# A hybrid GLA and sparse-attention block on eight cores: a plain load for the first weight block, another order of the weight stream, lower parts written in place, and a ring of 11 slots

### What is the reference?

```python
h = rms_norm(x, g_mix[l])
z = h @ w_in[l]
gq, gk, gv, gr, glr, nq, nkv, ngate, mgate = jnp.split(z, split_points, axis=-1)
o_gla = gla_mixer(gq, gk, gv, gr, glr, w_gla_gate[l], b_gla_gate[l], g_gla_out[l])
o_nsa = nsa_mixer(nq, nkv, ngate, pe_cmp_k[l], w_cmp_k1[l], w_cmp_k2[l],
                  pe_cmp_v[l], w_cmp_v1[l], w_cmp_v2[l])
gate_a, gate_b = jnp.split(jax.nn.sigmoid(mgate), 2, axis=-1)
merged = gate_a * (o_gla @ w_proj_gla[l]) + gate_b * (o_nsa @ w_proj_nsa[l])
x = x + merged @ w_out[l]
h = rms_norm(x, g_ffn[l])
x = x + (jax.nn.silu(h @ w_ffn_gate[l]) * (h @ w_ffn_up[l])) @ w_ffn_down[l]
return rms_norm(x, g_final)
```

### What does the change do?

- The first block is loaded by a plain DMA that ScalarE issues, on every core, instead of a gather. On the queue of SyncE the first quarter of the tokens (`x_T`) goes ahead of the parameters and row numbers, and the other three quarters follow as soon as the first block has landed; `own_rows` comes behind them.
- The ring has 11 slots from the start, 13 once `gv1` is done and 15 once the compression's last block is done (before: 8, 10); the double buffers become 9 (before: 8). The zeroes of the slots are spread over VectorE, ScalarE and GpSimd.
- Own blocks begin at step 4 instead of step 0: 58 of the 86 lie in the steps 4 to 19, 16 in the steps 20 to 27, 12 in the last four.
- The lower parts are written back into the slot of their block instead of into `w_lo`, which is dropped. Room comes from there, from some tensors laid over each other and from the scratch of dynamic DMA, which is set to 2048 bytes, with the base of the tensors at 2176 instead of 16512.
- `token_sums`, `own_gains`, the folds and `roots_in` move by a step or so; four warm-up matmuls instead of five.

```diff
-SLOTS, EARLY, MORE = 8, 2, 6
-POOL_ZEROES, DVE_ZEROES = (1, 4, 6, 7), (0, 2, 3, 5)
+SLOTS, EARLY, LATE = 11, 2, 2
+SCRATCH = 2048
+DVE_ZEROES, ACT_ZEROES, POOL_ZEROES = (1, 2, 3), (4,), (5, 6, 7, 8, 9, 10)
...
-RAMP, OWN_STEPS = 6, 86
-WARM = 5
+BUSY, OWN_STEPS = 4, 86
+OWN_BUSY, OWN_CMP = 58, 16
+WARM = 4
...
 def own_of_step(s):
-    first, end = (min(i, RAMP) + (OWN_STEPS - RAMP) * max(i - RAMP, 0) // (STEPS - RAMP) for i in (s, s + 1))
-    return range(first, end)
+    def ahead(i):
+        if i <= CMP_FROM:
+            return OWN_BUSY * max(i - BUSY, 0) // (CMP_FROM - BUSY)
+        if i <= CMP_FROM + CMP_BLOCKS:
+            return OWN_BUSY + OWN_CMP * (i - CMP_FROM) // CMP_BLOCKS
+        last = STEPS - CMP_FROM - CMP_BLOCKS
+        return OWN_BUSY + OWN_CMP + (OWN_STEPS - OWN_BUSY - OWN_CMP) * (i - CMP_FROM - CMP_BLOCKS) // last
+    return range(ahead(s), ahead(s + 1))
...
-    free, held = deque((s, 0) for s in range(SLOTS)), [0] * (SLOTS + EARLY)
+    free, held = deque((s, 0) for s in range(SLOTS)), [0] * (SLOTS + EARLY + LATE)
...
             if done == LAST_BLOCK["gv1"]:
                 free.extend((SLOTS + i, done + 1) for i in range(EARLY))
+            if done == LAST_BLOCK["hidden"]:
+                free.extend((SLOTS + EARLY + i, done + 1) for i in range(LATE))
...
-        base = [16512]
+        base = [SCRATCH + 128]
...
-            sp.dma_start(row_index[:, :], rows).then_inc(S["rows_landed"], 16)
-            sp.dma_start(par[:, :], params).then_inc(S["par_landed"], 16)
...
             quarter(0)
-            wait_block(PLACE["kv", 0])
+            sp.dma_start(par[:, :], params).then_inc(S["par_landed"], 16)
+            sp.dma_start(row_index[:, :], rows).then_inc(S["rows_landed"], 16)
+            sp.wait_ge(S["first_landed"], 16)
+            for c in range(1, 4):
+                quarter(c)
             sp.dma_start(h_own_T[:, :, :], own_rows).then_inc(S["own_T_landed"], 16)
-            quarter(1)
-            wait_block(PLACE["kv", 1])
-            quarter(2)
-            quarter(3)
-            wait_block(PLACE["kv", 2])
...
+            act.dma_start(ring[0][:, :], wstream[0]).then_inc(S["first_landed"], 16)
...
-                    nc.vector.tensor_tensor(w_lo[half][:, :], part, f32(w_hi[half][:, :]), ALU.subtract).then_inc(
+                    nc.vector.tensor_tensor(lower_half(s, half), part, f32(w_hi[half][:, :]), ALU.subtract).then_inc(
                         S["lo_ready"], 1)
...
-    nc = bacc.Bacc("TRN2", target_bir_lowering=False, num_devices=CORES)
+    nc = bacc.Bacc("TRN2", target_bir_lowering=False, num_devices=CORES,
+                   dynamic_dma_scratch_size=SCRATCH)
```

More of the change, by code:

```diff
@@ L154 @@
 LAST_KV = PLACE["kv", STEPS - 1]
-SINGLES = LAST_KV + SLOTS + EARLY
+SINGLES = LAST_KV + SLOTS + EARLY + LATE
 SINGLES -= (len(ORDER) - SINGLES) % 2
 PAIRS = (len(ORDER) - SINGLES) // 2
-DOUBLE_SLOTS = (SLOTS + EARLY + MORE) // 2
+DOUBLE_OF = {**{slot: slot // 2 for slot in range(SLOTS)}, **{SLOTS + i: 6 + i // 2 for i in range(EARLY + LATE)}}
+LOWER_DOUBLE, DOUBLE_SLOTS = 8, 9
 def place_blocks():
-    free, held = deque((s, 0) for s in range(SLOTS)), [0] * (SLOTS + EARLY)
+    free, held = deque((s, 0) for s in range(SLOTS)), [0] * (SLOTS + EARLY + LATE)
     places, done = [], 0
@@ L182, in place_pairs @@
 def place_pairs():
-    freed = {(SLOTS + EARLY) // 2 + i: LAST_KV + 1 for i in range(MORE // 2)}
+    freed = {LOWER_DOUBLE: LAST_KV + 1, DOUBLE_OF[SLOTS - 1]: LAST_KV + 1}
     for n, (slot, _, _) in enumerate(PLACES):
-        freed[slot // 2] = max(freed.get(slot // 2, 0), n + 1)
+        d = DOUBLE_OF[slot]
+        freed[d] = max(freed.get(d, 0), n + 1)
     order, held, places = sorted(freed, key=lambda d: (freed[d], -d)), {d: 0 for d in freed}, []
@@ L234, in build @@
         ring = [at(f"ring{s}", (P, SB), R_RING + 8 * K * s) for s in range(SLOTS)]
[L236 to L240, removed]
+        R_W, R_LOWER, R_UPPER = region(8 * K), region(16 * K), region(16 * K)
+        h_hi, h_lo = at("h_hi", (P, KT, SEQ), R_UPPER, F32R), at("h_lo", (P, KT, SEQ), R_LOWER, F32R)
+        w_hi = [at(f"w_hi{i}", (P, SB // 2), R_W + 4 * K * i, F32R) for i in range(2)]
         R_OWN = region(4 * K)
@@ L264, in build @@
         hid_gate, diag = at("hid_gate", (P, CMP_HIDDEN), R_HID), at("diag", (P, NT, P), R_HID)
-        glr_T = sb("glr_T", P, SEQ)
         R_HID_T = region(K)
@@ L268, in build @@
         k_cmp_T = sb("k_cmp_T", P, NC4)
-        v_cmp = sb("v_cmp", NCMP, KV_HEADS, HD)
+        R_VC = region(2 * K)
+        v_cmp, glr_T = at("v_cmp", (NCMP, KV_HEADS, HD), R_VC), at("glr_T", (P, SEQ), R_VC)
+        chunk_keep = at("chunk_keep", (P, SEQ), R_VC + K)
         nmax = sb("nmax", P, 2, 3)
         coef = sb("coef", P, 2, 3)
-        chunk_keep = sb("chunk_keep", P, SEQ)
         R_X, R_GK, R_B, R_LOG, R_KSW = (region(s * K) for s in (16, 8, 8, 8, 8))
@@ L276, in build @@
         double = [at(f"double{i}", (P, 2 * SB), r) for i, r in enumerate(
-            [R_RING + 16 * K * d for d in range(SLOTS // 2)] + [R_GK, R_H, R_H + 16 * K, R_W])]
-        ring += [at(f"ring{SLOTS + i}", (P, SB), R_GK + 8 * K * i) for i in range(EARLY)]
+            [R_RING + 16 * K * d for d in range(6)] + [R_GK, R_X, R_LOWER])]
+        R_SLOTS = [R_RING + 8 * K * i for i in range(SLOTS)] + [r + 8 * K * i for r in (R_GK, R_X) for i in range(2)]
+        ring += [at(f"ring{s}", (P, SB), R_SLOTS[s]) for s in range(SLOTS, SLOTS + EARLY + LATE)]
+        ring_lo = [at(f"ring_lo{s}", (P, SB), r, F32R) for s, r in enumerate(R_SLOTS)]
         h_tok = at("h_tok", (P, NT, D), R_X)
@@ L295, in build @@
         vsw = at("vsw", (P, 2, NT, COL), R_LOG)
-        later = [R_X]
+        later = [R_UPPER]
         def late(name, *shape):
@@ L301, in late @@
             later[0] += 4 * int(np.prod(shape[1:]))
-            assert later[0] <= R_X + 16 * K
+            assert later[0] <= R_UPPER + 16 * K
             return at(name, shape, r)
@@ L317, in build @@
         y = at("y", (P, U, COL), R_KSW + 4 * K)
[L318 to L321, removed]
+        g_fin = at("g_fin", (P, U, COL), R_UPPER)
+        ffn_gate = at("ffn_gate", (P, COL), R_UPPER + 4 * K)
+        act_st = at("act_st", (P, COL), R_UPPER + 6 * K)
+        late_junk = at("late_junk", (P, COL), R_UPPER + 8 * K)
         banks = [ctx.enter_context(nc.psum_tensor(f"bank{n}", [P, COL], F32)) for n in range(8)]
@@ L326, in build @@
         tp = banks[6:8]
-        names = """const_landed rows_landed own_T_landed xT_landed0 xT_landed1 xT_landed2 xT_landed3 own_ready h_lo_ready xres_landed pool_zeroed dve_zeroed par_landed x_landed0 x_landed1 ws_landed gate_landed
+        names = """first_landed const_landed rows_landed own_T_landed xT_landed0 xT_landed1 xT_landed2 xT_landed3 own_ready h_lo_ready xres_landed pool_zeroed dve_zeroed act_zeroed par_landed x_landed0 x_landed1 ws_landed gate_landed
             masks_landed gains_landed w2_landed out_stored
@@ L336, in build @@
             merged_ready sumsq_ffn sigmoid_ready sumsq_out y_ready""".split()
-        S = {n: ctx.enter_context(nc.semaphore(n)) for n in names + [f"landed{s}" for s in range(SLOTS + EARLY)] + [
+        S = {n: ctx.enter_context(nc.semaphore(n)) for n in names + [f"landed{s}" for s in range(SLOTS + EARLY + LATE)] + [
             f"pair_landed{d}" for d in range(DOUBLE_SLOTS)]}
@@ L373, in f32, with lower_half, wait_landed @@
             return ap.bitcast(F32)
+        def lower_half(s, half):
+            slot = PLACES[PLACE["kv", s]][0]
+            return ring_lo[slot][:, half * SB // 2:(half + 1) * SB // 2]
+        def wait_landed(eng, n):
+            slot, held, _ = PLACES[n]
+            if n == 0:
+                eng.wait_ge(S["first_landed"], 16)
+            else:
+                eng.wait_ge(S[f"landed{slot}"], 16 * (held + (slot != 0)))
         def by_tile(t, u=0, f=4):
@@ L391, in _ @@
         def _(sp):
-            sp.dma_start(row_index[:, :], rows).then_inc(S["rows_landed"], 16)
-            sp.dma_start(par[:, :], params).then_inc(S["par_landed"], 16)
             def quarter(c):
                 sp.dma_start(x_T[:, 4 * c:4 * c + 4, :], x_rows[c]).then_inc(S[f"xT_landed{c}"], 16)
-            def wait_block(n):
-                slot, held, _ = PLACES[n]
-                sp.wait_ge(S[f"landed{slot}"], 16 * (held + 1))
             quarter(0)
-            wait_block(PLACE["kv", 0])
-            sp.dma_start(h_own_T[:, :, :], own_rows).then_inc(S["own_T_landed"], 16)
-            quarter(1)
-            wait_block(PLACE["kv", 1])
-            quarter(2)
-            quarter(3)
-            wait_block(PLACE["kv", 2])
+            sp.dma_start(par[:, :], params).then_inc(S["par_landed"], 16)
[3 more added lines that the diff above has]
+                quarter(c)
+            sp.dma_start(h_own_T[:, :, :], own_rows).then_inc(S["own_T_landed"], 16)
             sp.dma_start(const_first[:, :], consts[:, 0:FIRST]).then_inc(S["const_landed"], 16)
@@ L433, in zero @@
```

(48 more changed lines are left out.)

### What did one profiled run look like?

One profiled execution on the slowest core, in us unless ns is written; L12 is line 12 of the kernel. 1 busy time (PEld: TensorE's weight loads), 2 busy tenths in 40 slices (PEclk: granted clock), 3 DMA queues, 4 the chain that ended last, 5 costly groups with the idle time before them and its releaser, 6 DMA issues.

```text
span 855.7 us, 9534 instructions; the slowest of 8 cores (763.6 to 855.7 us)
## 1 busy us (share of the span) xinstructions
PE 767.2 (90%) x4158; PEld 392.6 (46%) x4158; DVE 203.5 (24%) x310; ACT 141.3 (17%) x212; POOL 240.9 (28%) x231
## 2 busy tenths in 40 slices
PE   6799999999999999999999999977777787877875
PEld 4677766776767655555344333222222222422221
DVE  5563574313351121331333011000000000000001
ACT  2532442111121122322242000200000000000000
POOL 8232344233243443452211222221221212211200
PEclk9899999999999999999999999999999999999999
DMA  8978799896889999999999999999999999999994
GB/s 290 409 293 341 299 348 360 335 371 252 321 308 372 406 407 413 388 412 419 425 434 426 401 429 431 431 430 431 430 430 431 431 430 430 430 431 432 429 431 169
DMA packets 34036, 331.29 MB, mean 387 GB/s; under 512 B 4037, under 2 KB 4165, under 8 KB 5706
## 3 DMA queue, kind: packets, MB, share of 16 engines
q0 software_dynamic: 31536, 322.98, 91.7%
q1 hardware_dynamic: 2458, 7.70, 2.5%
HBM read 330.13 MB, written 0.52 MB: 386 GB/s over the span
## 4 chain that ended last, share of the span: by engine, by line
PE 62%; DMA 34%; DVE 1%; issue 1%; ACT 1%; DVEq 0%; POOLq 0%; SPq 0%; ACTq 0%
DMA double<-wpairs,row_index 32%; PE bank L561 32%; PE bank L590 16%; PE bank L582 5%; PE bank L694 2%; PE bank L605 2%; DMA x_T<-x_rows 1%; PE bank L757 1%; PE bank L732 1%; DMA ring<-wstream,row_index 1%; PE bank L505 1%; PE bank L742 0%; PE bank L680 0%; PE bank L754 0%; PE bank L652 0%
## 5 line engine op out<-in xcount | busy, mean ns | idle before, releaser
L446 POOL DMA_INDIRECT ring<-wstream,row_index x130 | 144.4, 1111 | 240.8 <-PE bank L590 139.8
L561 PE MATMUL bank<-double,f_T 128*64 128x512 f32 (+1 forms) x768 | 162.1, 563 | 43.3 <-DMA double<-wpairs,row_index 43.3
L466 POOL DMA_INDIRECT double<-wpairs,row_index x89 | 88.1, 990 | 329.7 <-PE bank L561 313.0
L561 PE MATMUL bank<-ring,h_own_T 128*64 128x512 f32 x576 | 129.9, 597 | 1.6 <-DVE h_own_T L1219 1.6
L561 PEld LDWEIGHTS bank<-double,f_T 128*64 128x64 f32 x768 | 53.3, 136 | 147.5 <-issue 87.8
L590 PE MATMUL bank<-h_hi,w_hi 128*128 128x256 f32 x384 | 112.5, 293 | 7.5 <-DVE w_lo L1245 7.5
L1245 DVE TENSOR_TENSOR w_lo<-ring,w_hi 128x1024 fp32r<-128x1024 f32 x64 | 77.2, 1224 | 163.8 <-ACT w_hi L938 163.7
L590 PE MATMUL bank<-h_lo,w_hi 128*128 128x256 f32 x384 | 109.6, 285 | 0.0
L590 PE MATMUL bank<-h_hi,w_lo 128*128 128x256 f32 x384 | 109.5, 285 | 0.0
L938 ACT ACTIVATE w_hi<-ring 128x1024 fp32r<-128x1024 f32 x64 | 66.2, 1054 | 241.9 <-PE bank L590 144.5
L561 PE MATMUL bank<-double,act_T 128*64 128x512 f32 x352 | 82.1, 609 | 23.8 <-DMA double<-wpairs,row_index 23.7
(11 more groups left out here) (180 smaller groups left out, 530.4 us busy)
## 6 DMA issues: line engine op xcount, KB each, us to landing
ring<-wstream,row_index POOLq DMA_INDIRECT x130, 8.8
x_T<-x_rows SPq DMA_DIRECT2D x4, 512.0 KB, 11.0
h_tok<-x_all SPq DMA_DIRECT2D x2, 1024.0 KB, 9.7
double<-wpairs,row_index POOLq DMA_INDIRECT x89, 34.3
h_own_T<-own_rows SPq DMA_DIRECT2D x1, 512.0 KB, 8.7
ws<-wsmall SPq DMA_DIRECT2D x1, 512.0 KB, 13.3
w_gate_sb<-w_gate SPq DMA_DIRECT2D x1, 512.0 KB, 16.5
x_res<-x_own SPq DMA_DIRECT2D x1, 512.0 KB, 8.1
```

What stands on the lines that cost most here:

```text
L446: nc.gpsimd.indirect_dma_start(ring[PLACES[n][0]][:, :], None, stream_rows, bass.IndirectOffsetOnAxis(ap=row_index[:, 0:1], axis=0), eleme ...
L466: nc.gpsimd.indirect_dma_start(double[d][:, :], None, pair_rows, bass.IndirectOffsetOnAxis(ap=row_index[:, 0:1], axis=0), element_offset=m ...
L561: end = nc.tensor.matmul(acc_of(name)[j * T:(j + 1) * T, 0:width], stationary(name, k, j), w[:, i * width:(i + 1) * width], start=k == 0 a ...
```

### How fast was the old version?

| what | value |
|---|---|
| time, median of 3 runs | 857.56 us (857.46 to 865.05) |
| profiled execution, its span on the slowest core (core 5) | 855.7 us |
| TensorE (PE) busy | 767.2 us, 90% of the span |
| VectorE, ScalarE, GpSimd busy | 203.5, 141.3, 240.9 us |
| bytes moved, mean rate | 331.29 MB, 387 GB/s |
| chain that ended last | PE 62%, DMA 34% |

### What happened to the run time?

New time over old: 0.9908, so faster.

| what | before | after |
|---|---|---|
| time, median of 20 runs each | 857.63 us | 849.72 us |
| ratio of the times | | 0.9908, 95% interval 0.9887 to 0.9930 |
| span of the profiled execution, slowest core | 855.7 us | 846.9 us |
| PE busy; bytes moved; mean rate | 767.2 us; 331.29 MB; 387 GB/s | 764.8 us; 331.29 MB; 391 GB/s |
| four working cores, profiled execution | 854.8 to 855.7 us | 846.6 to 846.9 us |

The change gains 7.9 us. That is the way that was forecast, and a little over a quarter of the 27.6 us that were.

The account below looks back on a forecast made before the run. The prediction took TensorE to bound the first half and the DMA engines the second. From 857.6 us it took 24 for blocks landed early and 6 for the start, added 2 for stalls: 829.6, given as 830 us, range 809 to 853.

Parts of the forecast that it names:

- What bounds the halves: Whole kernel: TensorE bounds the first half, through the 32 shared blocks; the DMA engines bound the second, at 430 GB/s.
- the ring stands empty at 402 us: End of the shared blocks, kernel before: the 182 blocks arriving later are exactly the 182 still to be used.
- About 10 blocks landed and unused when the shared blocks end: End of the shared blocks, after the change: 11 slots, 15 late, leave about 10 blocks landed and unused.
- each of these blocks is worth 2.44 us, 24 us in all: End of the kernel: each block landed early saves 2.44 us at 430 GB/s, 24 us for about 10.
- the early start is worth 6 us, less 2 for stalls: Kernel start: plain first block and early quarters start the dense stretch sooner, gaining 6 us; some stalls return 2 us.
- The 0.09 for slower: Whole kernel: a chance of 0.09 that the change makes it slower, beside 0.80 faster and 0.11 within 1%.

### Why the prediction had the direction right and the size wrong

**Main cause of the measured gain.** The time falls by 7.9 us because the double buffers, which take the blocks behind the shared ones, hold 18 blocks instead of 16, and because TensorE gets through the shared part and the attention stage sooner. (The attention stage runs from the end of the last shared block, near 402 us, to the products with `pnsa`, near 470 us; the lead is the number of blocks that have landed and are not yet used.) From the end of the attention stage to the last wait for data it took 371.7 us before and 366.6 after, 5.1 us less, the price of two blocks (2 x 2.44 = 4.9 us). With the changed kernel cut back to 8 double buffers it took 371.7 us again, with 7 it took 375.1. The attention stage itself ends 3.7 us sooner (473.3 to 469.6 us). Together that is 8.8 us, the difference of the two profiled spans (855.7 and 846.9).

**What bounds the halves: right.** The prediction said that TensorE bounds the part up to the last shared block and the transfers the end. TensorE is busy in all of 200 to 350 us before and after, and in 650 to 750 us both kernels move 431 GB/s.

**That the ring stands empty at 402 us in the kernel before: the first step that failed.** The prediction counted 182 blocks as still to be used when the last shared block ends. It was 186, since the four own blocks of the last step come behind that block: TensorE takes 22 own blocks between 402.2 and 472.7 us, and 164 follow. By the bytes that were still to come, 6.8 of the 186 had landed. Taking the full 430 GB/s for all of the last 443 us added little to the error: the profile has 427 GB/s up to 472.7 us and 424 from there to the last landing.

**About 10 blocks landed and unused when the shared blocks end: near.** It was 11.2. But against the 6.8 of the kernel before that is 4.4 more and not 10, which at 2.44 us each would be 11 us and not 24.

**That each of these blocks is worth 2.44 us, 24 us in all: the second step that failed.** What the term stood for, less time behind the attention stage, measured 5.1 us. The prediction carried the lead across that stage as if the stage used blocks as fast as they come. There TensorE spends about half of each 7.55 us on the attention's scores, transposes and products (two own blocks at 1.77 us leave 4.0 of it) and frees two blocks, and the transfers bring two in 4.9 us. The lead refills anyway, from 6.8 to 13.4 blocks before the change, until the room is full; a larger lead only makes the transfers rest sooner (358 GB/s instead of 423 between 430 and 480 us). Two runs show it. The changed kernel with 8 double buffers had the larger lead at the last shared block (11.3 blocks against 6.8), and from the attention stage on it took the same 371.7 us as the kernel before. With the ring held at 11 single slots to the end, without the four that it gains later (13 and then 15 slots), the lead at the last shared block was 2.2 blocks less than after the change, the transfers did not rest between 430 and 480 us (428 GB/s), and the time was the same, 849.55 us against 849.72. With own blocks spread evenly instead of ahead of the compression it took 849.64 us. So neither the order nor the four later slots, taken back alone, show in the time; what counts is the room at the end of the attention stage, once it gets full.

Some lead is needed, though. The kernel before with nothing but a ninth double buffer, and for it the scratch of dynamic DMA at 2048 bytes, had 7.4 blocks after the last shared block, its transfers never rested between 430 and 480 us, and from the attention stage to the last wait for data it took 369.3 us, between 371.7 and 366.6; its time could not be told from that of the kernel before (ratio 0.998, interval 0.993 to 1.003). So part of what the two added blocks give rests on the longer ring or the order of the shared part, which of them is open: with the four later slots or the order undone alone, 9.0 and 10.4 blocks of lead were still enough.

**That the early start is worth 6 us, less 2 for stalls: near in size, by another way.** 3.7 us came through to the end of the attention stage. The 6 and the 2 were counted from no row, so that their difference fits is partly luck. The first shared block starts no sooner with the plain load: 13.83 us after, 13.44 before. It is the later ones that come sooner, the second at 23.87 instead of 28.20 us, and part of that is only the first own block, 1.9 us, which no longer stands between them. Counted in TensorE's time, the slowest core is busy for 43.2 of the first 60 us after the change and for 39.7 before, the warm-up left out, 3.5 us more, in both partly at a lower granted clock (after: 0.66 in 10 to 20 us and 0.83 in 20 to 30; before: 0.84 in 20 to 30 and 0.82 in 30 to 40). Which of the changes at the start brought this was not run apart. The gathers themselves start later, since the row numbers, behind the first quarter and the parameters on their queue, now land 7.5 us after their issue instead of 2.1. The first gather after the change, with its start, its length, the idle time before it and what ended that:

```profile
10.06 1.13 POOL L474 DMA_INDIRECT ring<-wstream,row_index  x1 [5.76 <-DMA row_index<-rows]
```

Before, it went out at 4.01 us. With the row numbers first on the queue again, everything else as changed, the time fell to 846.9 us, against 849.6 for the two kernels above, without the later slots and with the even spread, and the attention stage ended 2.7 us sooner. So what the start gains reaches the end in full.

**The 0.09 for slower: did not happen.** With the scratch of dynamic DMA at 2048 bytes the end is as fast as before: both kernels move 431 GB/s in 650 to 750 us. The gathers of pairs take 38.7 us from issue to landing instead of 34.3, which goes with the longer queue of nine buffers: with 8 of them in the changed kernel it is 34.3 us, with 7 it is 29.4.

### What carries over to other kernels?

In these runs more lead of loaded data was worth nothing where a later stage refilled it (11.3 blocks instead of 6.8 at the last shared block, with 8 double buffers, and the same 371.7 us behind the attention stage). Look for the last stage in which the compute frees buffers more slowly than the transfers fill them, and count the room at its end, since more lead than filled it was lost there. Ask of each stage for two numbers from the trace, the time between two buffers set free and the time to fill one; here 7.55 and 4.9 us told, in the trace of before already, that 24 us of lead could not pass. Count what is still to be used from the order of the stream, to the block: four blocks left out made a ring with 6.8 landed blocks look empty. At the start of a kernel look at the small transfer that the big ones need (here the row numbers: first on their queue, they brought 2.7 us), and put it first.

### What did the runs show of the hardware beside that?

On the slowest cores the first shared block took 6.0 us before the change and 8.0 after it, although it started at nearly the same time. Before, five warm-up matmuls were followed by 2.2 us of idle TensorE; after, four of them by 4.2 us. The stretch of 10 to 20 us on these cores, before and then after (window, busy us and count of PE, PEld, DVE, ACT and POOL, granted clock, DMA share, GB/s):

```profile
10.00:20.00 10.00, 7.20 (x51) 5.99 (x49) 4.05 (x7) 2.95 (x3) 9.13 (x10) 1.00 0.99 385
```
```profile
10.00:20.00 10.00, 6.17 (x34) 6.20 (x35) 5.62 (x10) 5.20 (x9) 8.59 (x7) 0.66 0.99 318
```

After the change the granted clock of the stretch was 0.66 instead of 1.00, and 34 matmuls instead of 51 lie in it: those of the shared block follow one another every 0.21 us up to 18.4 us and every 0.12 us behind that, where it was 0.12 us for all of them before. The other working cores show that this is not the change alone. Before it, the three others had a clock of 0.83 in the stretch, behind 3.5 to 4.4 us of idle TensorE, and took 7.4 to 7.5 us for the block. After it, two cores had 0.83 behind 4.5 and 4.8 us and took 7.5 us, and two had 0.66 behind 4.0 and 4.2 us and took 8.0 and 8.3 us. So the length of the idle time alone does not order the clock; what does is open.
